# Retention inside the mixing steps of a two-block transformer kernel: the keys' rotary turn, the decay tables and one cast change engines

## The chip, the cores and the metric

The kernel runs on one core of one Trainium2 chip. The metric is the device time of one execution in microseconds; the time before is the median of three runs. The engines named below are PE (TensorE: matrix products and transposes), DVE (VectorE), ACT (ScalarE), POOL (GpSimd) and SP (SyncE, which issues the DMAs). They run side by side, each in the order of its own instruction list, and meet through semaphores: an instruction waits until a counter has reached a value, and raises another counter when it is done.

## The reference

Two blocks follow one another on an activation of 512 tokens by 1024 features. The change lies in the first one, which has 8 heads of windowed attention and 8 heads of bidirectional retention, 64 wide each, and after them an output projection and a gated feed-forward net.

```
rq = rope(rq); rk = rope(rk) * 64 ** -0.5        # rope: x * cos + quarter_turn(x) * sin, quarter_turn = concat(-x2, x1)
inner = (q k^T) * dmat      dmat[n, m] = exp(log_gamma * (n - m)) for m <= n, per head, chunks of 128
cross = (q * xi) @ state    state' = gamma^128 * state + (k * zeta)^T v
ret   = forward + backward (mirrored, with its own decays)
y_ret = silu(rg) * rms_norm(ret, ret_norm_w)     # per head
h     = h + concat(y_attn, y_ret) @ w_out
```

The second block (a feed-forward net, an mLSTM, forgetting attention, a merge and another feed-forward net) isn't touched.

## The kernel before

Activations lie feature by token: 128 features on the partitions, 512 tokens along the free dimension. Every large product is made of three products of 32-bit operands that have been cut into a high part (`whi`, `xh`, `yh`: the value cast to the product's format) and a low part (`wlo`, `xl`, `yl`: the rest). A weight slab of 128 output features is loaded by DMA to `raw`, cast by ACT to `whi` (`split`, L912), and DVE or POOL writes `wlo` (`weight_low`, L1449). PE then makes 8 x 3 products per slab (`slab`, L430), and waits before a slab's first product for its `wlo`.

The mixing part is four steps, `mixing_step(t)` with t = 0 to 3, one function for each of PE (L619), ACT (L1048) and DVE (L1706). A step takes one pair of attention heads through the windowed attention in four blocks b = 0 to 3, and between its pieces projects and computes one pair of retention heads. Steps 1 and 2 are a hardware loop on ACT and DVE. Nothing plans the order: it is the order in which the three functions are written.

In block b the attention does this: PE makes the next block's scores (L520) with a mask added by small bf16 products (L526, L529); DVE takes the row maxima (L1661) and negates them (L1663); ACT takes exponentials (L1014); DVE inverts the sum (L1673) and scales (L1675); PE transposes (L541); ACT copies to SBUF (L1021); PE multiplies with the values (L556). Beside it, PE's projections of a step fill four retention slabs: 0 queries, 1 keys, 2 values, 3 gate.

- *Queries' rotary turn* (`ret_turn_queries`, L1582): four DVE products of 32 partitions each write to the swapped block of 32 partitions, then `rraw * cos` and a subtraction.
- *Keys' rotary turn* (`ret_turn_keys`, L560, and `ret_rope_keys`, L1596): PE multiplies the keys with a permutation matrix `rot` into a PSUM bank (L564) after slab 2's first half, ahead of the transposes of block 3. DVE multiplies the bank with sin (L1553), the keys with cos (L1555), and adds to `rkf` (L1602). PE transposes `rkf` (L570), and DVE makes `kz` out of that (L1629).
- *Decay tables* (`ret_decay_logs`, L1678, DVE): two products of a distance matrix with the forward log decay (L1682), two products of a reset pattern with the chunk decay to `gpat` (L1686), two additions of the backward part (L1690). ACT takes the exponential of `band` in block 2 (L1027). `band` is used for the inner scores (L1636), `gpat` in the state scans (L1646, L1647).
- *The tail of the step before*: ACT takes the inverse root of the mean square (`ret_roots`, L944 and L946) in block 0. DVE norms and gates in block 1 (`ret_gated`, L1695 and L1697), and after the maxima of block 1 casts `ry` to `yh` (L1701) and writes the low part `yl` (`ret_out`, L1703).

At the end of a step ACT loads the table set for Silu (L1071), takes Silu of the gate (L1073) and the square (L1075), casts a slab and loads the set for exponential and logarithm (L1077); the next step's copies follow.

Of the kernel before, what the change touches and what calls it, by code (L numbers as in the profile page):

```python
# [9 lines left out]
ALU = mybir.AluOpType  # L10
ACT = mybir.ActivationFunctionType
# [4 lines left out]
P = 128  # L16
# [3 lines left out]
NB = S // P  # L20
DH = 64
# [7 lines left out]
AH = 8  # L29
# [15 lines left out]
TILE = {}  # L45
# [28 lines left out]
def build(nc, x_in, cols_in, const_in, rel_in, w_in, wd_in, ada_in, c_in, gates_in, out):  # L74
    ctx = ExitStack()
    with ctx:
# [5 lines left out]
        def sem(name):  # L82
            if name not in sems:
                sems[name] = ctx.enter_context(nc.semaphore(name))
            return sems[name]

        def primed(count):

            return count + 1
# [159 lines left out]
        QT = 1 + AH // 2  # L249
# [166 lines left out]
        def _(pe):  # L416
# [140 lines left out]
                                              start=j == 0, stop=j == hi - lo, skip_group_check=True)  # L557
                mm.then_inc(sem("values"), 2)

            def ret_turn_keys(t):  # L560

                pe.wait_ge(sem("evac1"), primed(t * 2 + (TILE["ret"] // 2 + 1)))
                pe.wait_ge(sem("rope_out"), primed(t * 2 + QT))
                nc.tensor.matmul(bank[4][:], rot[:], rraw[:, 1, :], start=True, stop=True).then_inc(sem("rope_rot"), 1)  # L564

            def ret_keys_turn(t):

                pe.wait_ge(sem("rope_out"), primed(t * 2 + (QT + 2)))
# [50 lines left out]
            def mixing_step(t, more=True):  # L619


                for b in range(NB):
                    win_turn(t, 2 * b)
                    win_turn(t, 2 * b + 1)
                    if b == 0:
                        win_scores(t, 1)
                    elif b + 1 < NB:
                        win_scores(t, b + 1, beside=lambda: win_values(t, b - 1))
                    else:
                        win_values(t, NB - 2)  # L630
                    if b == 1:
                        wide("ret", t, 4, 1, part=(0, 6))
                    elif b == 0:
                        if t > 0:
                            wide("ret", t, 4, 0, part=(0, 4))
                            ret_sum(t - 1)
                        wide("ret", t, 4, 0, part=(4, KC))
                    else:
                        for j, lo, hi in RET_BESIDE[b]:
                            wide("ret", t, 4, j, part=(lo, hi))  # L640
                    if b == 2:
                        ret_turn_keys(t)
                win_values(t, NB - 1)
                ret_keys_turn(t)
                ret_scores()
                pe.wait_ge(sem("evac0"), primed(t * 2 + (TILE["ret"] // 2 + 2)))
                transpose_values(vraw, bank[4], "vT")
                wide("ret", t, 4, 3, part=(0, 5))
                ret_states(t)
                ret_inner(t)  # L650
                if more:
                    win_scores(t + 1, 0)
                wide("ret", t, 4, 3, part=(5, KC))
                ret_cross(t)
# [250 lines left out]
        def _(act):  # L905
# [130 lines left out]
            def ret_key_decays():  # L1036

                for d in range(2):
# [2 lines left out]
                                         scale=rel[:, 4 * P + d:4 * P + d + 1]).then_inc(sem("ret_consts"), 1)  # L1041
                    nc.scalar.activation(gam[H, :], lg[H, d * RH:(d + 1) * RH], ACT.Exp, scale=float(P)).then_inc(sem("ret_consts"), 1)

            def ret_roots(t):
                act.wait_ge(sem("ret_ss"), t + 1)
                inverse_root("ret", t, bank[7][:], rr[:], DH)

            def mixing_step(t, more=True, tail=True):  # L1048
                n = SLAB["ret"]
                for b in range(NB):  # L1050
                    win_copy(t, 2 * b)
                    win_copy(t, 2 * b + 1)
                    if b + 1 < NB:
                        win_exps(t, 2 * b + 2)
                        win_exps(t, 2 * b + 3)
                    if b == 0 and tail:
                        ret_roots(t - 1)
                    if b == 1:
                        split(t, 4, n, 2, WC)
                    if b == 2:  # L1060
                        split(t, 4, n, 3, WC)
                        ret_bands(t)
                act.wait_ge(sem("values"), t * 8 + 8)
                nc.scalar.activation(chunk(yh, t * 2), bank[7][:], ACT.Copy).then_inc(sem("y_hi"), 1)
                split(t, 4, n, 4, WC)
                act.wait_ge(sem("vT"), t + 2)
                nc.scalar.activation(rvtok[:].rearrange("p b n -> p (b n)"), bank[4][:], ACT.Copy).then_inc(sem("vtok"), 1)
                if more:
                    win_exps(t + 1, 0)
                    win_exps(t + 1, 1)  # L1070
                act.preload_act_table(ACT.Silu)  # L1071
                act.wait_ge(sem("evac1"), primed(t * 2 + (TILE["ret"] // 2 + 2)))
                nc.scalar.activation(rsil[:], rsil[:], ACT.Silu).then_inc(sem("ret_sil"), 1)  # L1073
                act.wait_ge(sem("ret_values"), t + 1)
                nc.scalar.activation(rsq[:], bank[4][:], ACT.Square).then_inc(sem("ret_sq"), 1)  # L1075
                split(t, 4, n, 5, WC)
                act.preload_act_table_set("natural_log_exp_and_others")  # L1077
# [29 lines left out]
                mixing_step(i + 1)  # L1107
            mixing_step(AH // 2 - 1, more=False)
            ret_roots(AH // 2 - 1)


            def square_added(r, name, i, s, weight):
# [325 lines left out]
        def _(dve):  # L1438
# [151 lines left out]
            def ret_rope_queries(t):  # L1590

                V.tensor_tensor(rt[:, 1, :], rraw[:, 0, :], cos[:], ALU.mult).then_inc(sem("rope_part"), 1)
                dve.wait_ge(sem("rope_part"), t * 7 + (2 * QT + 5))
                V.tensor_tensor(rqf[:], rt[:, 1, :], rt[:, 0, :], ALU.subtract).then_inc(sem("rope_out"), 1)

            def ret_rope_keys(t, part):  # L1596

                if part < 2:
                    rope_part(t * 2 + (QT + 1), 1, 4, part, t + (2 * QT + 1))
                else:  # L1600
                    dve.wait_ge(sem("rope_part"), t * 7 + (2 * QT + 7))
                    V.tensor_tensor(rkf[:], rt[:, 0, :], rt[:, 1, :], ALU.add).then_inc(sem("rope_out"), 1)  # L1602

            def ret_tile(t, j):

# [72 lines left out]
            def ret_decay_logs(t):  # L1678

                bands = [band[:, e * P:(e + 1) * P] for e in range(2)]  # L1680
                for e in range(2):
                    V.tensor_scalar(bands[e], rel[:, 0:P], lg[:, bass.ds(t * 2 + e, 1)], None,  # L1682
                                    ALU.mult).then_inc(sem("decay_log"), 1)
                for e in range(2):
                    at = slice(e * NB * DH, (e + 1) * NB * DH)
                    V.tensor_scalar(gpat[:, at], rel[:, 4 * P + 2 + at.start:4 * P + 2 + at.stop], gam[:, bass.ds(t * 2 + e, 1)], None,  # L1686
                                    ALU.mult).then_inc(sem("ret_g"), 1)
                for e in range(2):
                    dve.wait_ge(sem("decay_log"), t * 4 + 2)
                    V.scalar_tensor_tensor(bands[e], rel[:, P:2 * P], lg[:, bass.ds(t * 2 + (RH + e), 1)], bands[e], ALU.mult,  # L1690
                                           ALU.add).then_inc(sem("decay_log"), 1)
# [5 lines left out]
                V.scalar_tensor_tensor(ry[:], ry[:], c1("ret_norm", t), rsil[:], ALU.mult, ALU.mult).then_inc(sem("ret_y"), 1)  # L1697

            def ret_out(t):
                dve.wait_ge(sem("ret_y"), t + 1)  # L1700
                V.tensor_copy(chunk(yh, t * 2 + 1), ry[:]).then_inc(sem("ret_y_hi"), 1)  # L1701
                dve.wait_ge(sem("ret_y_hi"), t + 1)
                V.tensor_tensor(chunk(yl, t * 2 + 1), ry[:], chunk(yh, t * 2 + 1).bitcast(F32),  # L1703
                                ALU.subtract).then_inc(sem("y_lo"), 1)

            def mixing_step(t, more=True, tail=True):  # L1706
                n = SLAB["ret"]
                for b in range(NB):
                    if b > 0:
                        win_scale(t, 2 * b)  # L1710
                        win_scale(t, 2 * b + 1)
                    if b == 1:
                        if tail:
                            ret_gated(t - 1)
                        ret_tile(t, 0)
                        weight_low(t, 4, n, 1)
                    if b == 2:
                        weight_low(t, 4, n, 2)
                        ret_turn_queries(t)
                    if b == 0 and not tail:  # L1720
                        ret_decay_logs(t)
                    if b + 1 < NB:
                        win_maxima(t, 2 * b + 2)
                        win_maxima(t, 2 * b + 3)
                    if b == 0 and tail:
                        ret_decay_logs(t)
                    if b == 1 and tail:
                        ret_out(t - 1)
                    if b == 2:
                        ret_rope_queries(t)  # L1730
                        ret_tile(t, 1)
# [525 lines left out]
```

## Time and profile before

| | |
|---|---|
| median of 3 runs | 1979.48 us (1979.2 to 1979.71) |
| the profiled execution's own time | 1979.13 us |
| its span | 1977.3 us |
| PE busy over the span | 1965.5 us (99%) |
| DVE busy | 854.6 us (43%) |
| ACT busy | 771.4 us (39%) |
| POOL busy | 610.5 us (31%) |
| the four mixing steps | about 57 to 217 us of the span |

The page tells the busy time of each engine, then the groups of instructions by line. A share over the span is a mean over stages that have different limits. Matmuls are pipelined, so that a PE row's duration is longer than its distance to the next row; the distance from start to start is the better measure there. The same holds for ACT and DVE to a lesser degree, by about 0.1 us an instruction. "Idle before" is the time in which an engine had nothing to do ahead of an instruction, with the instruction that released it.

### The profile page before, as it was taken

The page shows a single profiled execution, that of the slowest core. Times are in us where ns is not written, and L with a number is a line of the kernel's source. Part 1 is how long each engine was busy: PE and PEld are TensorE (multiplying, and loading weights), DVE is VectorE, ACT ScalarE, POOL GpSimd, SP SyncE. Part 2 cuts the span into 40 slices and gives each one's busy share as a digit, 9 for nine tenths or more (in the row PEclk, how much of TensorE's full clock was granted, in tenths as well). Part 3 has the DMA queues.
Part 4 walks back from the last instruction along what each step waited for, and adds up shares of the span by engine and source line. Part 5 has one row for each costly group of instructions (what it writes and reads, how often), then busy time and mean ns, then how long its engine had stood idle before and what let it go on. Part 6 is the DMA issues. An engine that isn't in the chain of part 4 may idle for free. (4 is left out here: it accounts for less than half of the span.)

```text
span 1977.3 us, 27474 instructions
## 1 busy us (share of the span) xinstructions
PE 1965.5 (99%) x9500; PEld 1581.9 (80%) x9500; DVE 854.6 (43%) x1337; ACT 771.4 (39%) x1199; POOL 610.5 (31%) x241
## 2 busy tenths in 40 slices
PE   9999999999999999999999999999999999999999
PEld 7777878888888888888878877777788888888887
DVE  6888663332224434342284445555221363222200
ACT  7444442222223322332266566666422343322211
POOL 0000124444432344444313330000344423444443
PEclk9999999999999999999999999999999999999999
DMA  4111245543332555552212222112233323333322
GB/s 167 54 54 54 78 147 200 191 149 99 102 102 78 191 192 191 195 181 96 90 57 83 74 75 61 58 53 64 65 98 95 103 76 100 102 95 95 109 90 98
DMA packets 56644, 210.76 MB, mean 107 GB/s; under 512 B 6288, under 2 KB 7056, under 8 KB 56592
## 3 DMA queue, kind: packets, MB, share of 16 engines
q1 hardware_dynamic: 56592, 210.08, 32.7%
q8 instruction: 31, 0.51, 0.1%
q14 instruction: 21, 0.17, 0.0%
HBM read 207.96 MB, written 2.10 MB: 106 GB/s over the span
## 5 line engine op out<-in xcount | busy, mean ns | idle before, releaser
L382 POOL TENSOR_TENSOR wlo<-raw,whi 128x1024 fp32r<-128x1024 f32 (+1 forms) x234 | 602.8, 2576 | 1277.8 <-ACT whi L912 1277.8
L430 PE MATMUL bank<-xh,whi 128*128 128x512 f32 x1688 | 668.3, 396 | 2.9 <-DVE qz L1956 1.4
L430 PE MATMUL bank<-xh,wlo 128*128 128x512 f32 x1688 | 657.9, 390 | 0.0
L430 PE MATMUL bank<-xl,whi 128*128 128x512 f32 x1688 | 657.4, 389 | 0.0
L912 ACT ACTIVATE whi<-raw 128x1024 fp32r<-128x1024 f32 (+1 forms) x298 | 330.6, 1109 | 618.6 <-PE bank L430 606.1
L430 PEld LDWEIGHTS bank<-xh,whi 128*128 128x128 f32 x1688 | 317.0, 188 | 82.7 <-issue 13.6
L430 PEld LDWEIGHTS bank<-xh,wlo 128*128 128x128 f32 x1688 | 316.8, 188 | 66.8
L430 PEld LDWEIGHTS bank<-xl,whi 128*128 128x128 f32 x1688 | 317.2, 188 | 64.3 <-issue 1.0
L430 PE MATMUL bank<-acth,whi 128*128 128x512 f32 x528 | 205.6, 389 | 0.3 <-POOL wlo L382 0.3
L430 PE MATMUL bank<-acth,wlo 128*128 128x512 f32 x528 | 205.4, 389 | 0.0
L430 PE MATMUL bank<-actl,whi 128*128 128x512 f32 x528 | 205.4, 389 | 0.0
L1848 DVE SCALAR_TENSOR_TENSOR adaw<-adaw,crow 128x1024 f32<-128x1024 f32 x72 | 104.5, 1451 | 198.8 <-DMA adaw<-ada_dram 198.8
L1813 DVE TENSOR_TENSOR aprod<-bank,gsil 128x512 f32<-128x512 f32 x63 | 43.6, 692 | 209.0 <-PE bank L430 209.0
L1138 ACT ACTIVATE gsil<-bank 128x512 f32<-128x512 f32 x60 | 35.9, 598 | 225.5 <-PE bank L430 225.5
L430 PEld LDWEIGHTS bank<-acth,whi 128*128 128x128 f32 x528 | 99.1, 188 | 22.2 <-issue 1.5
L430 PEld LDWEIGHTS bank<-acth,wlo 128*128 128x128 f32 x528 | 99.1, 188 | 20.5
L430 PEld LDWEIGHTS bank<-actl,whi 128*128 128x128 f32 x528 | 99.1, 188 | 20.4
L1841 DVE TENSOR_TENSOR actl<-aprod,acth 128x512 f32 (+1 forms) x66 | 96.5, 1462 | 28.6 <-ACT acth L1143 26.8
L1784 DVE SCALAR_TENSOR_TENSOR h<-bank,gat,h 128x512 f32 (+1 forms) x24 | 18.0, 751 | 187.2 <-PE bank L430 187.2
L1449 DVE TENSOR_TENSOR wlo<-raw,whi 128x1024 fp32r<-128x1024 f32 x60 | 73.4, 1223 | 31.4 <-ACT whi L912 30.8
L1455 DVE TENSOR_TENSOR ssum<-ssum,sqn 128x512 f32<-128x512 f32 x28 | 74.3, 2653 | 27.6 <-ACT sqn L940 27.6
L1661 DVE TENSOR_REDUCE stat<-bank 128x1 f32<-128x257 f32 (+5 forms) x96 | 47.2, 491 | 48.1 <-PE bank L801 42.8
(322 smaller groups left out, 1916.1 us busy)
## 6 DMA issues: line engine op xcount, KB each, us to landing
raw<-w_dram SPq DMA_DIRECT2D x250, 512.0 KB, 3.6
adaw<-ada_dram SPq DMA_DIRECT2D x72, 512.0 KB, 4.3
raw<-wd_dram SPq DMA_DIRECT2D x48, 704.0 KB, 4.1
h<-x_dram SPq DMA_DIRECT2D x4, 512.0 KB, 6.5
out_dram<-h SPq DMA_DIRECT2D x8, 256.0 KB, 3.5
rel<-rel_dram SPq DMA_DIRECT2D x1, 513.0 KB, 5.9
crow<-c_dram SPq DMA_DIRECT2D x1, 512.0 KB, 3.6
gates_raw<-gates_dram SPq DMA_DIRECT2D x1, 384.0 KB, 5.3
```

Of the source, the lines that this page charges most:

```text
L382: nc.gpsimd.tensor_tensor(wlo[:, s, 0:width], raw[:, s, 0:width], whi[:, s, 0:width].bitcast(F32), ALU.subtract).then_inc(sem("w_lo"), 1)
L430: mm = nc.tensor.matmul(proj[b][:], w[:, s, W], v[:, k, :], start=first and j == 0 and a == 0, stop=last and j == len(chunks) - 1 and a == ...
L912: nc.scalar.activation(whi[:, s, 0:width], raw[:, s, 0:width], ACT.Copy).then_inc(sem("w_hi"), 1)
L1138: nc.scalar.activation(gsil[:, jj, :], proj[0][:], ACT.Silu).then_inc(sem("evac0"), 1)
L1449: V.tensor_tensor(wlo[:, n % 2, 0:WC], raw[:, n % 2, 0:WC], whi[:, n % 2, 0:WC].bitcast(F32), ALU.subtract).then_inc(sem("w_lo"), 1)
L1455: V.tensor_tensor(ssum[:], ssum[:], sqn[:, k, :], ALU.add).then_inc(sem("ssum"), 1)
L1661: V.tensor_reduce(st[:, 0:1], bank[2 + k % 2][:, at:at + width], AX.X, ALU.max).then_inc(sem("rowmax"), 1)
L1784: V.scalar_tensor_tensor(chunk(h, m), proj[s][:], gate(m), chunk(h, m), ALU.mult, ALU.add).then_inc(sem(f"evac{s}"), 1)
L1813: V.tensor_tensor(aprod[:, jj, :], proj[1][:], gsil[:, jj, :], ALU.mult).then_inc(sem("evac1"), 1)
L1841: V.tensor_tensor(chunk(actl, j), aprod[:, jj, :], chunk(acth, j).bitcast(F32), ALU.subtract).then_inc(sem("act_lo"), 1)
L1848: V.scalar_tensor_tensor(W, W, 1.0, crow[:], ALU.mult, ALU.mult, accum_out=modc[:, bass.ds(i * 4 + (r0 + s), 1)]).then_inc(sem("ada_acc"), 1)
```

## The change

PE no longer makes the permutation product of the keys. DVE turns the keys as it turns the queries, with four products of 32 partitions, and subtracts in place of adding. The products with the forward log decays and with the chunk decays (six DVE instructions were there, four of them move) are made by ACT in a new function `ret_decays`, called in block 0 after the copies and ahead of the exponentials, as activations with a scale that is read per partition. DVE keeps the two additions, which now come after the maxima of block 0 in every step (in step 0 they came before them). The cast of `ry` to `yh` is made by ACT in a new function `ret_high`, called in block 1 after the exponentials and ahead of the slab's cast; DVE's low part waits for it.

```diff
-            def ret_turn_keys(t):
-                pe.wait_ge(sem("evac1"), primed(t * 2 + (TILE["ret"] // 2 + 1)))
-                pe.wait_ge(sem("rope_out"), primed(t * 2 + QT))
-                nc.tensor.matmul(bank[4][:], rot[:], rraw[:, 1, :], start=True, stop=True).then_inc(sem("rope_rot"), 1)
...
-                    if b == 2:
-                        ret_turn_keys(t)
...
+            def ret_decays(t):
+                if not isinstance(t, int) or t > 0:
+                    act.wait_ge(sem("ret_decayed"), t * 2)
+                    act.wait_ge(sem("ret_state"), t * 2)
+                for e in range(2):
+                    nc.scalar.activation(band[:, e * P:(e + 1) * P], rel[:, 0:P], ACT.Identity,
+                                         scale=lg[:, bass.ds(t * 2 + e, 1)]).then_inc(sem("decay_log"), 1)
+                for e in range(2):
+                    at = slice(e * NB * DH, (e + 1) * NB * DH)
+                    nc.scalar.activation(gpat[:, at], rel[:, 4 * P + 2 + at.start:4 * P + 2 + at.stop], ACT.Identity,
+                                         scale=gam[:, bass.ds(t * 2 + e, 1)]).then_inc(sem("ret_g"), 1)
+            def ret_high(t):
+                act.wait_ge(sem("ret_y"), t + 1)
+                nc.scalar.activation(chunk(yh, t * 2 + 1), ry[:], ACT.Copy).then_inc(sem("ret_y_hi"), 1)
...
                     win_copy(t, 2 * b)
                     win_copy(t, 2 * b + 1)
+                    if b == 0:
+                        act.wait_ge(sem("ret_consts"), 12)
+                        ret_decays(t)
                     if b + 1 < NB:
                         win_exps(t, 2 * b + 2)
                         win_exps(t, 2 * b + 3)
                     if b == 0 and tail:
                         ret_roots(t - 1)
+                    if b == 1 and tail:
+                        ret_high(t - 1)
...
             ret_roots(AH // 2 - 1)
+            ret_high(AH // 2 - 1)
...
             def ret_rope_keys(t, part):
-                if part < 2:
-                    rope_part(t * 2 + (QT + 1), 1, 4, part, t + (2 * QT + 1))
+                if part == 0:
+                    dve.wait_ge(sem("rope_out"), primed(t * 2 + (QT + 1)))
+                    dve.wait_ge(sem("evac1"), primed(t * 2 + (TILE["ret"] // 2 + 1)))
+                    for q in range(4):
+                        R, O = slice(q * 32, q * 32 + 32), slice((q ^ 1) * 32, (q ^ 1) * 32 + 32)
+                        V.tensor_tensor(rt[O, 0, :], rraw[R, 1, :], sin[R, :], ALU.mult).then_inc(sem("rope_part"), 1)
+                elif part == 1:
+                    V.tensor_tensor(rt[:, 1, :], rraw[:, 1, :], cos[:], ALU.mult).then_inc(sem("rope_part"), 1)
                 else:
-                    V.tensor_tensor(rkf[:], rt[:, 0, :], rt[:, 1, :], ALU.add).then_inc(sem("rope_out"), 1)
+                    V.tensor_tensor(rkf[:], rt[:, 1, :], rt[:, 0, :], ALU.subtract).then_inc(sem("rope_out"), 1)
...
             def ret_out(t):
-                dve.wait_ge(sem("ret_y"), t + 1)
-                V.tensor_copy(chunk(yh, t * 2 + 1), ry[:]).then_inc(sem("ret_y_hi"), 1)
                 dve.wait_ge(sem("ret_y_hi"), t + 1)
```

The rest of the diff adjusts the counts of `rope_part` (10 a step in place of 7) and takes the four products out of DVE's `ret_decay_logs`.

## Rows read from the trace of the kernel before

**Rows 1.** The page: busy us (share of the span) xinstructions, by engine

```profile
PE 1965.5 (99%) x9500; PEld 1581.9 (80%) x9500; DVE 854.6 (43%) x1337; ACT 771.4 (39%) x1199; POOL 610.5 (31%) x241
```

**Rows 2.** Windows: stretch, its us, busy (instructions) of each engine, clock, DMA

```profile
57.00:217.00 160.00, 159.54 (x1042) 120.70 (x1041) 134.37 (x277) 71.72 (x145) 0.00 (x0) 1.00 0.17 53
```

**Rows 3.** Waits of PE, 57 to 217 us: us in total, times, longest

```profile
PE bank L564 <- DVE rraw L1608: 0.3, 1, 0.3
```

**Rows 4.** Timeline of PE in step 2: start us, us, line, out<-in

```profile
144.58 0.22 PE L529 MATMUL bank<-leb,identb 128*128 128x128 bf16 x1
144.74 0.50 PE L430 MATMUL bank<-xh,whi 128*128 128x512 f32 x1
...
155.77 1.13 PE L564 MATMUL bank<-rraw,rot 128*128 128x512 f32 x2
156.73 0.60 PE L541 MATMUL bank<-ident,prob 128*128 128x128 f32 x4
157.26 0.88 PE L556 MATMUL bank<-pT,vtok 128*64 128x128 f32 x12
```

**Rows 5.** Timeline of ACT: ahead of step 0, then step 2

```profile
51.09 0.68 ACT L1033 ACTIVATE xi<-rel,lgp 128x128 f32<-128x128 f32 x2
...
138.30 0.66 ACT L1021 ACTIVATE pT<-bank 128x256 f32<-128x256 f32 x2
138.84 0.59 ACT L1014 ACTIVATE prob<-bank,stat 128x385 f32<-128x385 f32 x1
...
140.69 0.63 ACT L946 ACTIVATE rr<-rr 128x512 f32<-128x512 f32 x1
...
146.26 0.58 ACT L1014 ACTIVATE prob<-bank,stat 128x385 f32<-128x385 f32 x1
...
146.83 1.05 ACT L912 ACTIVATE whi<-raw 128x1024 fp32r<-128x1024 f32 x1
```

**Rows 6.** Timeline of DVE: steps 0 and 1, step 2, step 3 [idle before]

```profile
59.10 0.61 DVE L1690 SCALAR_TENSOR_TENSOR band<-rel,lg,band 128x128 f32<-128x128 f32 x2
...
104.62 0.56 DVE L1661 TENSOR_REDUCE stat<-bank 128x1 f32<-128x385 f32 x1 [0.24 <-PE bank L529]
...
139.55 0.16 DVE L1673 RECIPROCAL stat<-stat 128x1 f32<-128x1 f32 x1 [0.61 <-ACT prob L1014]
...
143.47 1.22 DVE L1449 TENSOR_TENSOR wlo<-raw,whi 128x1024 fp32r<-128x1024 f32 x1
144.72 0.56 DVE L1661 TENSOR_REDUCE stat<-bank 128x1 f32<-128x385 f32 x1
...
146.07 0.15 DVE L1663 TENSOR_SCALAR stat<-stat 128x1 f32<-128x1 f32 x1
146.22 0.43 DVE L1701 CAST yh<-ry 128x512 f32 x1
146.77 0.69 DVE L1703 TENSOR_TENSOR yl<-ry,yh 128x512 f32 x1
...
149.68 2.83 DVE L1588 TENSOR_TENSOR rt<-rraw,sin 32x512 f32<-32x512 f32 x4
...
156.28 0.35 DVE L1675 TENSOR_SCALAR prob<-prob,stat 128x256 f32<-128x256 f32 x1
157.02 0.69 DVE L1553 TENSOR_TENSOR rt<-bank,sin 128x512 f32<-128x512 f32 x1 [0.39 <-PE bank L564]
...
158.95 1.22 DVE L1449 TENSOR_TENSOR wlo<-raw,whi 128x1024 fp32r<-128x1024 f32 x1
...
162.38 1.29 DVE L1629 TENSOR_TENSOR kz<-bank,zeta 128x512 f32<-128x512 f32 x2 [0.57 <-PE bank L570]
...
184.87 0.56 DVE L1661 TENSOR_REDUCE stat<-bank 128x1 f32<-128x385 f32 x1 [0.20 <-issue]
```

**Rows 7.** ACT with a per-partition scale: durations min/median/max ns, first and last start

```profile
L1033 ACT ACTIVATE xi<-rel,lgp x8: 387/388/403, 37.1 to 51.4; 128x128 f32<-128x128 f32 x8
L950 ACT ACTIVATE xh<-h,col x16: 705/708/727, 8.5 to 259.7; 128x512 fp32r<-128x512 f32 x10, - x6
```

More of the change, by code:

```diff
@@ L1592, in ret_rope_queries @@
                 V.tensor_tensor(rt[:, 1, :], rraw[:, 0, :], cos[:], ALU.mult).then_inc(sem("rope_part"), 1)
-                dve.wait_ge(sem("rope_part"), t * 7 + (2 * QT + 5))
+                dve.wait_ge(sem("rope_part"), t * 10 + (2 * QT + 5))
                 V.tensor_tensor(rqf[:], rt[:, 1, :], rt[:, 0, :], ALU.subtract).then_inc(sem("rope_out"), 1)
             def ret_rope_keys(t, part):
-                if part < 2:
-                    rope_part(t * 2 + (QT + 1), 1, 4, part, t + (2 * QT + 1))
-                else:
-                    dve.wait_ge(sem("rope_part"), t * 7 + (2 * QT + 7))
-                    V.tensor_tensor(rkf[:], rt[:, 0, :], rt[:, 1, :], ALU.add).then_inc(sem("rope_out"), 1)
+                if part == 0:
[6 more added lines that the diff above has]
+                    V.tensor_tensor(rt[:, 1, :], rraw[:, 1, :], cos[:], ALU.mult).then_inc(sem("rope_part"), 1)
+                else:
+                    dve.wait_ge(sem("rope_part"), t * 10 + (2 * QT + 10))
+                    V.tensor_tensor(rkf[:], rt[:, 1, :], rt[:, 0, :], ALU.subtract).then_inc(sem("rope_out"), 1)
             def ret_tile(t, j):
@@ L1681, in ret_decay_logs @@
                 for e in range(2):
[L1682 to L1688, printed above, removed]
                     dve.wait_ge(sem("decay_log"), t * 4 + 2)
@@ L1719, in mixing_step @@
                         ret_turn_queries(t)
-                    if b == 0 and not tail:
-                        ret_decay_logs(t)
                     if b + 1 < NB:
@@ L1724, in mixing_step @@
                         win_maxima(t, 2 * b + 3)
-                    if b == 0 and tail:
+                    if b == 0:
                         ret_decay_logs(t)
```

## The prediction

> **What bounds the kernel now.** The page's busy shares come first: TensorE (PE) is busy 99% of the span, VectorE (DVE) 43% and ScalarE (ACT) 39% [rows 1]. Read alone, they say that work taken off PE is time won and that work given to the others is free. The change touches only the four mixing steps, about 57 to 217 us, so I asked for that stretch alone: PE 159.5 of 160 us busy, DVE 134.4 (84%), ACT 71.7, GpSimd nothing [rows 2]. DVE there is nearly as full as PE, and the waits of PE there come to 0.3 us [rows 3]. The clock is 1.00 throughout, 2.4 GHz, and is no part of the argument.
>
> A full PE with a nearly full DVE asks for margins. I followed the step from 137 to 177 us row by row.
> - PE starts projection slab 1 of the step at 144.74, 0.16 us after the mask product before it, where such rows follow each other by 0.06 [rows 4]. The slab waits for wlo, which DVE writes from 143.47 for 1.22 us, to 144.69 [rows 6]. So PE is already waiting, by about 0.1 us.
> - Two transposes of softmax weights need `prob` scaled by DVE. The second scale before them ends at 156.28 + 0.35 = 156.63 [rows 6]; PE comes to the transposes at 156.73, and only because the permutation product stood ahead of them from 155.77 [rows 4].
> - What sets DVE's time before 143.47 is ACT. ACT makes two copies from 138.30, exponentials from 138.84, two roots, the second from 140.69 for 0.63 us [rows 5]. DVE sat idle 0.61 us for the exponential [rows 6].
> So there is a loop through one step: ACT copies, exponentials, roots; DVE gating, wlo, maxima, scales, rotary parts, kz, decays, scans, next step's scales, rsil; ACT's Silu, square, table load, next copies. A step takes 40.1 us (144.72 - 104.62, the same row of two steps [rows 6]) by either, which is why PE shows as busy and the others as idle here and there.
>
> **The change part by part, for one middle step.**
> 1. *The product goes.* PE's two passes hold it from 155.77 to 156.73, 0.96 us [rows 4]; four steps give 3.8 us if nothing is late. What is late next is the scale at 156.63: taking out the product can bring the transposes forward only to about 156.7. The gain is near nothing as DVE stands, and less once DVE moves back.
> 2. *Decay logs and state decays move to ACT*, after the copies and ahead of the exponentials. Removing them from DVE wins nothing on the path: DVE went on to wait 0.61 us for the exponential after them [rows 6]. On ACT they are four activations with a per-partition scale. A 128-column one takes 0.39 us, and two take 0.68 us together, so the second starts 0.29 us after the first [rows 7, 5]. No row has 256 columns with such a scale; the 512-column one takes 0.71 [rows 7], so 0.39 + (0.71 - 0.39)/3 = 0.50, less the same 0.10 overlap, 0.40. Sum 2 x 0.29 + 2 x 0.40 = 1.38 us. Bounds: all four end to end, 2 x 0.39 + 2 x 0.50 = 1.78; at best 0.25 each, 1.0, because even the copies from PSUM with 256 columns follow each other by (138.84 - 138.30)/2 = 0.27 [rows 5]. I take 1.38, which is nearest to the 128-column rows. Queued behind it are two exponentials and two roots, and DVE's scales, gating, query tile and wlo wait for these. All slip by 1.38 in steps 1, 2 and 3. In step 0 ACT has time before its first maxima, and nothing slips from this.
>    The two remaining log additions (0.61 us a pair in step 0 [rows 6]) come after the maxima. In steps 1 to 3 they lie in the wait for the exponential. In step 0 they push the scales back; I count 0.2.
> 3. *The output's high cast moves to ACT*, behind the exponentials that follow the second maximum. Before, DVE ends that maximum's negation at 146.07 + 0.15 = 146.22, casts (0.43), and starts the low part at 146.77, 0.55 later [rows 6]. Now ACT starts the exponential 0.04 after the negation (146.26), spends 0.57 to 146.83 on it [rows 5], then some 0.63 on the cast (the second root, with as many columns from SBUF, takes that [rows 5]), then 0.05 for the signal: 1.29. DVE stands idle meanwhile, and everything behind it waits: +0.75 a step. Bounds: 0.55 if the cast is as short as DVE's own 0.43 [rows 6]; 1.0 if ACT is itself late. It is paid three times; in step 3 I allow 0.9, an estimate, since DVE's rows there stand closer together. After the last step it falls in PE's first output slabs and costs nothing.
> 4. *The slip meets slack.* DVE waited 0.24 us in step 1, about 0.1 in step 2 (wlo's next row comes 1.25 after it, not 1.14) and 0.20 in step 3 for PE's scores at the maxima [rows 6], with a little dispatch beside; this goes first: -0.7 in all.
> 5. *The keys' quarter turn.* Before, from the last scale's end to kz is 162.38 - 156.63 = 5.75 us, which holds 0.39 waiting for the product, then vraw's and kz's waits for PE [rows 6]. Now: four 32-partition products, 2.86 (the queries' from 149.68 take 2.83 [rows 6]); cosine part and sum, 158.95 - 157.02 = 1.93 less the 0.60 of the old sine product, 1.33; wlo 1.14 (its 1.22 less the overlap), vraw 0.60: 5.93. The waits shrink away and cover 1.5 of the addition; +0.2 a step is left. Below: 0 if dispatch is tighter. Above: 0.6, if PE reaches the keys' transposes before rkf is done. By my times rkf ends 0.3 to 0.4 us ahead of PE, since PE is itself late.
>
> So the loop grows by 1.38 + 0.75 + 0.2 - 0.1 = 2.2 us per middle step, and PE, which has no work to put there, waits twice: about 1.4 us ahead of slab 1, and again ahead of the transposes that the product used to cover.
>
> **Sum.** Step 0: +0.4 (0.2 logs, 0.2 keys). Steps 1 and 2: +1.9 (more slack at the maxima) and +2.2. Step 3: 1.38 + 0.9 - 0.3 = +2.0 up to the last scale. There PE picks up: it starts the values 0.63 after the scale's end before (157.26 against 156.63 [rows 4, 6]) and 0.32 after it now, -0.3; behind it PE's own work of step 3 is the longer. Total +6.2. After the mixing steps PE takes the delay along unchanged, since nothing later was waiting for time. The profiled execution took 1979.13 us (span 1977.3); 1979.13 + 6.2 = 1985.3, and the median of the runs is 0.35 above the profiled one, so **1985.5 us**.
>
> Here the Trainium skill speaks against me. Perfetto Trace Analysis, Identifying the Most-Contended Engine, says that the engine with the highest occupancy is the one to relieve; relieved PE, loaded DVE and ACT at 43% and 39%, would be a gain. The same page's Optimization Strategy says that regimes differ and that gaps in the regime count; this trace agrees with that part, with DVE at 84% in the stretch [rows 2]. ScalarE: Activation LUTs, Rules for kernel authors, gives about 0.3 us plus 0.83 ns per element for an activation, by which the four would take 1.8 us and the sum would be 7.5; the row's 0.29 from start to start speaks for overlap and so for less.
>
> **Rivals.**
> - *PE bound as the page reads (faster).* Place: the product. The additions all lie in DVE's and ACT's idle time, and PE gives back 4 x 0.95 + 0.3 of waits: 1979.1 - 4.1 = 1975.0. It decides if DVE is ready with the scales a microsecond before PE in each step. For it: busy 99%. Against: 156.63 against 156.73, and the wlo of 144.69.
> - *ACT's four pieces are hidden.* If the exponentials turned out to have slack, 3 x 1.38 goes and 2.1 is left (cast and keys): 1981.5, within the noise of no change. Against: DVE idle for the exponential, 0.61.
> - *The keys come late as well.* If rkf ends after PE arrives, about 0.5 a step on top, 2.0 over four: 1987.5. For it: the margin is only 0.3.
>
> **How the numbers follow.** My forecast 0.70, keys late 0.10, hidden pieces 0.12, PE bound 0.08. The forecast's own range is 1983.8 (pieces 1.0 and cast 0.55, three times) to 1987.5 (1.78 and 1.0). To leave out no more than 2 in 10 the range reaches a little toward the hidden case and up to the late keys: 1982.5 to 1988.0. Within 0.2% of before is what a measurement can't tell from no change: 3.96 us, up to 1983.4. Slower by more takes nearly all of the forecast and the late keys, 0.79; same the hidden pieces and a rest, 0.13; faster 0.08.
>
> **What would show it.** PE's row L564 gone, eight instructions fewer. In steps 1 to 3: PE waiting 1 to 1.7 us for wlo (L1449) ahead of slab 1, and 1.2 us for DVE's scale ahead of the transposes; exponentials 1.4 us later after the table load; DVE waiting 0.7 us for ACT's cast; the middle steps 42.0 to 42.3 us apart instead of 40.1; no wait at the keys' transposes. Wrong would be: PE without waits, steps of 39.1 us, or a step that grows by under 1 us.

## The result, and the profile after

The changed kernel takes 1986.44 us (median of 7 runs, 1985.9 to 1986.55) against 1979.48 (1979.2 to 1980.12): ratio 1.0034, 95% interval 1.0024 to 1.0044. That is 7.0 us slower; 1985.5 was forecast.

The page after, busy time by engine:

```profile
PE 1964.5 (99%) x9492; PEld 1580.6 (80%) x9492; DVE 858.8 (43%) x1329; ACT 779.0 (39%) x1219; POOL 610.4 (31%) x241
```

The shares are those of [rows 1] to the digit: PE 99%, DVE 43%, ACT 39%. PE has 8 products less. Nothing on this line tells a reader that the kernel became slower. The waits of PE in the mixing steps, 57 to 225 us, do (us in total, times, longest):

```profile
PE bank L541 <- DVE prob L1697: 4.2, 6, 1.3
PE bank L430 <- DVE wlo L1465: 4.0, 3, 1.4
```

They stand against the 0.3 us of [rows 3], at the two places that the forecast named: the transposes of the softmax weights wait for VectorE's scales, and slab 1 waits for its `wlo`. In the middle step, PE's timeline after:

```profile
149.00 0.50 PE L430 MATMUL bank<-xh,whi 128*128 128x512 f32 x1 [1.38 <-DVE wlo L1465]
...
161.21 0.90 PE L541 MATMUL bank<-ident,prob 128*128 128x128 f32 x4 [1.26 <-DVE prob L1697]
162.04 0.88 PE L556 MATMUL bank<-pT,vtok 128*64 128x128 f32 x12
...
166.38 0.66 PE L564 MATMUL bank<-ident,rkf 128*128 128x128 f32 x4
```

Before, the product filled PE's time ahead of these transposes [rows 4]. Now there is idle time of 1.26 us there, more than the product's 0.96. ACT's timeline after, same step:

```profile
141.19 0.66 ACT L1013 ACTIVATE pT<-bank 128x256 f32<-128x256 f32 x2
141.74 0.69 ACT L1042 ACTIVATE band<-rel,lg 128x128 f32<-128x128 f32 x2
142.32 0.90 ACT L1046 ACTIVATE gpat<-rel,gam 128x256 f32<-128x256 f32 x2
143.12 0.57 ACT L1006 ACTIVATE prob<-bank,stat 128x385 f32<-128x385 f32 x1
...
150.39 0.58 ACT L1006 ACTIVATE prob<-bank,stat 128x385 f32<-128x385 f32 x1
150.87 0.19 ACT L1006 ACTIVATION_READ_ACCUMULATOR prob<-bank,stat 128x1 f32 x1
150.96 0.62 ACT L1052 ACTIVATE yh<-ry 128x512 f32 x1
```

From the first decay piece to the exponential are 143.12 - 141.74 = 1.38 us; in [rows 5] the exponential followed the copies at once. DVE's timeline after:

```profile
142.58 0.61 DVE L1705 SCALAR_TENSOR_TENSOR band<-rel,lg,band 128x128 f32<-128x128 f32 x2 [2.30 <-ACT band L1042]
143.81 0.16 DVE L1695 RECIPROCAL stat<-stat 128x1 f32<-128x1 f32 x1 [0.62 <-ACT prob L1006]
...
147.72 1.22 DVE L1465 TENSOR_TENSOR wlo<-raw,whi 128x1024 fp32r<-128x1024 f32 x1
148.86 0.55 DVE L1683 TENSOR_REDUCE stat<-bank 128x1 f32<-128x385 f32 x1
...
150.20 0.15 DVE L1685 TENSOR_SCALAR stat<-stat 128x1 f32<-128x1 f32 x1
151.77 0.69 DVE L1716 TENSOR_TENSOR yl<-ry,yh 128x512 f32 x1 [1.41 <-ACT yh L1052]
...
161.26 0.35 DVE L1697 TENSOR_SCALAR prob<-prob,stat 128x256 f32<-128x256 f32 x1
161.65 2.83 DVE L1619 TENSOR_TENSOR rt<-rraw,sin 32x512 f32<-32x512 f32 x4
164.51 0.69 DVE L1621 TENSOR_TENSOR rt<-rraw,cos 128x512 f32<-128x512 f32 x1
165.24 0.69 DVE L1624 TENSOR_TENSOR rkf<-rt 128x512 f32<-128x512 f32 x1
...
167.58 1.28 DVE L1651 TENSOR_TENSOR kz<-bank,zeta 128x512 f32<-128x512 f32 x2
```

DVE idles 1.41 us for ACT's cast, where it spent 0.55 with its own [rows 6]. The waits at the first product of sines and at kz are gone: from the scales on DVE runs without a gap, and it is what the others wait for.

**A ruler for the mixing steps.** For each run I take the start of the first transposes of values ahead of step 0 (L486) and the starts of the four products of squares at the tails of the steps (PE's row that reads `rsq` with the full `blk`). They cut the stretch into four steps. Before: 57.62, 98.48, 138.58, 178.68, 214.83; after: 58.08, 98.98, 141.41, 183.82, 221.80. One of these rows after, and one of before (columns as in the timelines):

```profile
183.82 1.02 PE L611 MATMUL bank<-rsq,blk 128*128 128x512 f32 x2
```
```profile
98.48 1.02 PE L617 MATMUL bank<-rsq,blk 128*128 128x512 f32 x2
```

The lengths in us:

| run | step 0 | 1 | 2 | 3 | mixing | against before | median time |
|---|---|---|---|---|---|---|---|
| before | 40.86 | 40.10 | 40.09 | 36.15 | 157.21 | | 1979.5 to 1979.7 |
| changed | 40.90 | 42.43 | 42.41 | 37.98 | 163.72 | +6.51 | 1986.44 |
| no_product | 40.61 | 39.89 | 39.88 | 35.97 | 156.34 | -0.87 | 1978.70 |
| turn_alone | 40.61 | 40.23 | 40.23 | 35.95 | 157.01 | -0.20 | 1979.13 |
| decays_alone | 41.12 | 41.15 | 41.37 | 37.31 | 160.95 | +3.74 | 1983.69 |
| cast_alone | 40.82 | 40.97 | 40.96 | 37.04 | 159.79 | +2.58 | 1982.02 |
| turn_and_decays | 40.89 | 41.58 | 41.54 | 37.11 | 161.12 | +3.91 | 1983.66 |
| turn_and_cast | 40.61 | 41.11 | 41.09 | 36.84 | 159.65 | +2.44 | 1981.97 |
| late_decays | 40.71 | 41.11 | 41.10 | 36.87 | 159.78 | +2.57 | 1982.36 |
| early_cast | 40.91 | 41.11 | 41.14 | 36.83 | 159.99 | +2.78 | 1982.60 |
| turn_early_cast | 40.59 | 39.81 | 39.77 | 35.68 | 155.85 | -1.36 | 1978.47 |
| both_moves_late_early | 40.67 | 40.29 | 40.29 | 36.01 | 157.27 | +0.06 | 1979.90 |
| turn_early_cast_pool | 44.03 | 41.25 | 41.25 | 39.08 | 165.61 | +8.40 | 1986.51 |
| product_early_cast_pool | 42.42 | 41.28 | 41.25 | 37.49 | 162.45 | +5.24 | 1985.64 |

Of the 7.0 us, 6.5 are made in the mixing steps, 0.04 in step 0 and the rest in steps 1 to 3. The profiled execution came into them 0.46 us later than before; the transfers of `x` took 7.0 us to land against 6.5 (medians of four), and that start varies from 57.6 to 59.5 us over the profiled executions, also where nothing ahead of it was changed. So the lengths are the better measure of a mechanism, and the medians of the time.

### The profile page after: what moved, and what is told of

The parts are those of the page before. It is cut to its first block and busy times, and to the rows that moved or that the text cites. A ratio compares the mean times of both kernels' runs of the same rounds, so it can differ in the third digit from the quotient of the medians.

```text
span 1984.5 us, 27471 instructions
## 1 busy us (share of the span) xinstructions
PE 1964.5 (99%) x9492; PEld 1580.6 (80%) x9492; DVE 858.8 (43%) x1329; ACT 779.0 (39%) x1219; POOL 610.4 (31%) x241
```

## The experiments

**The product alone.** Is PE the bound, as its 99% say? Edit of the kernel before: no product, and an instruction of the same length in place of the one that read it. The keys stay unturned in this kernel.

```diff
-                    if b == 2:
-                        ret_turn_keys(t)
...
-                if part < 2:
-                    rope_part(t * 2 + (QT + 1), 1, 4, part, t + (2 * QT + 1))
+                if part == 0:
...
+                    V.tensor_tensor(rt[:, 0, :], rraw[:, 1, :], sin[:], ALU.mult).then_inc(sem("rope_part"), 1)
```

> The kernel before without the permutation product: VectorE multiplies the unturned keys with sin in one 128-partition product in its place, so this part of the computation is left out and VectorE's work keeps its length. Loop theory: the product only covers the wait for the softmax scales; PE comes to the transposes a microsecond early and waits there for the second scale. VectorE's own wait of 0.3 to 0.4 us for the product goes. Change -0.3 us a step, -1.2 in all: 1978.3. PE-bound rival: 4 x 0.95 and the 0.3 of waits are given back, -4.1: 1975.4.

Measured: 1978.70 against 1979.47 (ratio 0.9996, 0.9987 to 1.0005), mixing -0.87. Four products of 0.96 us are gone, and less than a quarter of their time comes back. PE's timeline of this run at the place:

```profile
116.93 0.90 PE L541 MATMUL bank<-ident,prob 128*128 128x128 f32 x4 [0.77 <-DVE prob L1671]
```

The idle time that the product covered is now visible. The PE-bound rival, which asked for 1975.4, falls. Whether the product alone gives anything at all isn't shown by the times, whose interval holds 1.

**Each part alone.** The three parts of the change, each put by itself into the kernel before. They are the pieces of the diff shown above.

> The kernel before with only the keys' turn moved to VectorE (product gone, four 32-partition products added). Loop theory: +0.2 us a step on VectorE's side, taken up by the 0.6 us of slack at the maxima: within 0.4 us of before, 1979.1 to 1979.9. PE-bound rival: -3 to -4 us, 1976. Late-keys rival: PE waits for rkf, +0.5 a step, 1981.5.

Measured: 1979.13, ratio 0.9999 (0.9989 to 1.0008), mixing -0.20. The longer turn costs VectorE what the vanished waits give it. PE waits 1.8 us for the scales in the four steps instead of making products.

> The kernel before with only the decay logs and state decays moved to ScalarE. Loop theory: 1.38 us ahead of the exponentials and roots in steps 1 to 3, less 0.7 of slack at the maxima: +3.4 to +3.6, 1983.0. Rival (ScalarE at 39% has room, pieces hidden): within 0.5 of before.

Measured: 1983.69 against 1979.47, ratio 1.0021 (1.0012 to 1.003), mixing +3.74. The rival with hidden pieces falls.

> The kernel before with only the cast of ry to yh moved to ScalarE. Loop theory: VectorE waits 0.75 us longer in steps 1 to 3, less 0.7 of slack at the maxima: +1.6 to +1.8, 1981.2. Rival (a cast off VectorE is a gain of 0.55 a step, or hidden): 1977.8 to 1979.5.

Measured: 1982.02, ratio 1.0013 (1.0004 to 1.0022), mixing +2.58, which is more than the 1.7 expected. VectorE's timeline of this run, in steps 1 and 3, shows two things:

```profile
104.81 0.56 DVE L1669 TENSOR_REDUCE stat<-bank 128x1 f32<-128x385 f32 x1 [0.25 <-PE bank L529]
...
106.16 0.15 DVE L1671 TENSOR_SCALAR stat<-stat 128x1 f32<-128x1 f32 x1
107.74 0.69 DVE L1709 TENSOR_TENSOR yl<-ry,yh 128x512 f32 x1 [1.42 <-ACT yh L1047]
...
186.79 0.56 DVE L1669 TENSOR_REDUCE stat<-bank 128x1 f32<-128x385 f32 x1 [0.21 <-issue]
```

The wait for the cast is 1.42 us, so the step costs 0.87 and not 0.75. And the slack at the maxima, 0.24 us in step 1 and 0.20 in step 3 before [rows 6], is still 0.25 and 0.21. I had it absorb the first of the delay. The cast's wait lies behind the maxima of its own step, and in the next step the scores come from a PE that is late by as much: from PE's product of squares to these maxima steps 2 and 3 take what they took before, within 0.02 us.

**Two parts together.**

> The changed kernel with the cast of ry back on VectorE. Loop theory: the cast's wait of 1.3 us in place of 0.55 goes in steps 1 to 3, about 2.4 less than the changed kernel: 1984.0. If the cast on ScalarE were free or a gain in company of the others: 1986.4 or more.

> The changed kernel with the decay logs and state decays back on VectorE, where they lie in its wait for the exponential. Loop theory: three times 1.38 less, 1986.4 - 4.2: 1982.2, near the sum of turn alone and cast alone (1981.7). Rival (the pieces cost nothing): 1986.4.

Measured: 1983.66 (turn_and_decays, ratio 1.0021) and 1981.97 (turn_and_cast, 1.0012), mixing +3.91 and +2.44. Taking the cast out of the changed kernel gives back 6.51 - 3.91 = 2.6 us, taking the decays out 6.51 - 2.44 = 4.1 us. The three parts alone sum to -0.20 + 3.74 + 2.58 = 6.12 of the 6.51: the parts add, as they do if they lie one behind the other on one loop. Decays and cast without the turn were not run.

**Place or engine: the decays.** The four activations stay on ScalarE and move behind the roots; VectorE's log additions follow the maxima of block 1.

```diff
-                    if b == 0:
-                        act.wait_ge(sem("ret_consts"), 12)
-                        ret_decays(t)
...
                     if b == 0 and tail:
                         ret_roots(t - 1)
+                    if b == 0:
+                        act.wait_ge(sem("ret_consts"), 12)
+                        ret_decays(t)
...
-                    if b == 0:
+                    if b == 1:
                         ret_decay_logs(t)
```

> The changed kernel with the same four activations on ScalarE, made after the roots instead of ahead of the exponentials; VectorE's two log additions come after the maxima of block 1, in the wait for the cast. Loop theory: it is the place and not the engine that costs, so this equals the kernel without them on ScalarE: 1982.2. Rival (the four activations cost their 1.4 us anywhere on ScalarE): 1986.4.

Measured: 1982.36 (ratio 1.0014, 1.0005 to 1.0023), mixing +2.57, steps of 41.11 and 41.10 against 41.11 and 41.09 of turn_and_cast. ScalarE's timeline of this run:

```profile
100.88 0.63 ACT L938 ACTIVATE rr<-rr 128x512 f32<-128x512 f32 x1
101.42 0.68 ACT L1042 ACTIVATE band<-rel,lg 128x128 f32<-128x128 f32 x2
102.00 0.89 ACT L1046 ACTIVATE gpat<-rel,gam 128x256 f32<-128x256 f32 x2
104.71 0.87 ACT L1013 ACTIVATE pT<-bank 128x384 f32<-128x384 f32 x2 [1.82 <-PE bank L556]
```

The same instructions with the same durations cost nothing here: ScalarE waits for PE behind them anyway. VectorE's two additions moved in the same edit, but they lie in a wait in both kernels: in the changed one VectorE still waits 0.6 us for the exponential behind them, here 0.75 us for the cast. It was the place.

**Place or engine: the cast.** In the changed kernel `ret_high` moves ahead of block 1's copies.

```diff
                 for b in range(NB):
+                    if b == 1 and tail:
+                        ret_high(t - 1)
                     win_copy(t, 2 * b)
...
-                    if b == 1 and tail:
-                        ret_high(t - 1)
```

> The changed kernel with ScalarE's cast of ry made at the start of block 1, ahead of the copies, where ScalarE waits 1.8 us for PE, instead of after block 1's exponentials. Loop theory: VectorE no longer waits 1.4 us before the low part; 3 x 1.2 to 1.4 less: 1982.5. Rival (the cast's wait is covered by others, or the cast delays the copies on which PE waits): 1985.5 to 1987.

Measured: 1982.60 (ratio 1.0015, 1.0006 to 1.0024), mixing +2.78, so 3.7 below the changed kernel. VectorE's low part now follows the last negation without a wait:

```profile
107.62 0.16 DVE L1685 TENSOR_SCALAR stat<-stat 128x1 f32<-128x1 f32 x1
107.79 0.69 DVE L1716 TENSOR_TENSOR yl<-ry,yh 128x512 f32 x1
```

This run differs from turn_and_decays only in the engine that casts, and is 1.1 us shorter: 1982.60 (1982.11 to 1983.20) against 1983.66 (1983.18 to 1984.28), mixing 159.99 against 161.12. In this place the cast on ScalarE is a small gain, while behind the exponentials it was a loss of 2.6.

**Both moves together.**

> The changed kernel with both moves: the four decay activations after the roots, the cast ahead of block 1's copies. Each move alone gave back about 4 us. Loop theory: the cast's wait, in which the two log additions were hidden in late_decays, is gone, so the additions (0.53 us a step) come onto VectorE's path: 1978.0 plus 3 to 4 x 0.53 = 1979.3. If the gains simply add, 1986.4 - 4.0 - 3.8 = 1978.6.

Measured: 1979.90, ratio 1.0 (0.9991 to 1.0009), mixing +0.06. The gains of the two moves in mixing, 3.94 and 3.73, would make 7.67; together they are 6.45, so 1.2 is lost, of the 1.6 to 2.1 expected for the additions. In late_decays the two log additions filled the wait for the cast; with the cast early there is no such wait, and they stand on the path:

```profile
107.15 0.15 DVE L1685 TENSOR_SCALAR stat<-stat 128x1 f32<-128x1 f32 x1
107.36 0.62 DVE L1705 SCALAR_TENSOR_TENSOR band<-rel,lg,band 128x128 f32<-128x128 f32 x2
107.89 0.69 DVE L1716 TENSOR_TENSOR yl<-ry,yh 128x512 f32 x1
```

**The version that this points to.** The decay tables go back to VectorE, ahead of its wait for the exponential where they are free; the cast stays on ScalarE, early; the turn stays on VectorE. It is turn_and_cast with the edit of early_cast.

> The keys' turn on VectorE, the cast on ScalarE at the start of block 1 ahead of the copies, the decay tables on VectorE as before. Loop theory: VectorE loses the 0.55 us of its cast a step and nothing is put ahead of it, turn alone (1979.2) - 1.6 = 1977.6. Rival (PE's order bounds this now, or the cast early costs the copies): 1979 or more.

Measured: 1978.47 against 1979.69, ratio 0.9992 (0.9983 to 1.0001), mixing -1.36, steps of 39.8. It is clearly faster than the changed kernel. That it beats the kernel before is not shown by its times, whose interval reaches 1; the profile's steps are 0.3 us shorter each. The gain expected over turn_alone was 1.6; mixing shows 1.16, the medians 0.7. PE's waits fall to 0.3 us in the list of waits of this run, and yet PE isn't the bound: a step without the product would be at most 39.1 us by PE alone (40.1 less 0.96), and these are 39.8. What is left hides inside groups of rows that the list doesn't count:

```profile
156.19 0.39 PE L430 MATMUL bank<-xh,wlo 128*128 128x512 f32 x1
156.70 0.90 PE L541 MATMUL bank<-ident,prob 128*128 128x128 f32 x4
157.53 0.88 PE L556 MATMUL bank<-pT,vtok 128*64 128x128 f32 x12
```

The transposes start 0.51 us after the last product of the slab, where others follow it by 0.24, and from them to the values are 0.83 us, against 0.53 in [rows 4]. Each is about 0.3 us of waiting for the scales.

**GpSimd as a way out.** Slab 3's low part moves from VectorE to the idle GpSimd, with the turn on VectorE, and again with the product on PE.

```diff
+            for t in range(AH // 2):
+                n = SLAB["ret"] + 4 * t + 3
+                pool.wait_ge(sem("w_lo"), primed(n))
+                pool.wait_ge(sem("w_hi"), n + 1)
+                nc.gpsimd.tensor_tensor(wlo[:, n % 2, 0:WC], raw[:, n % 2, 0:WC], whi[:, n % 2, 0:WC].bitcast(F32),
+                                        ALU.subtract).then_inc(sem("w_lo"), 1)
...
-                weight_low(t, 4, n, 3)
```

> As turn_early_cast, and the low part of weight slab 3 in each step is made by GpSimd, which is idle in these steps, instead of VectorE. Loop theory: another 1.1 us a step leaves VectorE's chain until PE itself is the longer one: 39.1 us a step, 1975 to 1976.3. Rival (GpSimd and VectorE slow each other, or GpSimd's 2.6 us makes the slab late): 1978 or more.

> As turn_early_cast_pool, but with the keys' permutation product on PE as before. It tells what the product costs once VectorE has room. Loop theory: PE is the longer one here with 40.0 us a step, 1978.3 to 1978.8, 2.5 to 3.5 above the version without the product. If VectorE's chain still bounds both, the two are within 1 us.

Measured: 1986.51 (ratio 1.0034, 1.0022 to 1.0046) and 1985.64 (1.0028, 1.0018 to 1.0038). The loop theory had taken the transfer of work as free, and missed by ten microseconds. GpSimd's and VectorE's timelines of the first of them:

```profile
118.27 2.35 POOL L400 TENSOR_TENSOR wlo<-raw,whi 128x1024 fp32r<-128x1024 f32 x1 [40.51 <-ACT whi L910]
```
```profile
118.61 2.15 DVE L1687 TENSOR_SCALAR prob<-prob,stat 128x256 f32<-128x256 f32 x1
120.69 0.15 DVE L1685 RECIPROCAL stat<-stat 128x1 f32<-128x1 f32 x1
120.87 0.35 DVE L1687 TENSOR_SCALAR prob<-prob,stat 128x256 f32<-128x256 f32 x1
```

VectorE's scale takes 2.15 us where the same instruction 2 us later takes 0.35; it ends at 120.76, 0.14 after GpSimd's at 120.62. In all four steps of both runs it is this instruction that meets GpSimd's, and it takes 2.15 to 2.17 us each time. It is the one on which PE waits (in the first run 8.2 us in four times, the longest 2.1; in the second 4.5, the longest 1.1). The Trainium skill (SBUF — State Buffer, SBUF: two separate sides) tells that GpSimd and VectorE share a port pair as an exclusive lock, which the instruction that starts first can hold for its whole length; here GpSimd's started 0.34 us before VectorE's, and the 2.15 agrees. So what the product costs once VectorE has room isn't told by this pair: both have middle steps of 41.25 to 41.28, set by the blocked scale. It stays open.

Steps 0 and 3 of the first run are longer still, by 3.4 us each against turn_early_cast, where the middle steps are longer by 1.45. Part of that is PE's clock. The windows around these places tell it (columns as in [rows 2]):

```profile
78.00:84.50 6.50, 6.48 (x34) 4.74 (x36) 4.72 (x8) 0.66 (x2) 0.00 (x0) 0.74 0.27 81
203.00:212.00 9.00, 8.72 (x59) 6.45 (x60) 6.72 (x13) 2.20 (x4) 0.06 (x1) 0.81 0.18 60
```
```profile
77.96 0.90 PE L547 MATMUL bank<-ident,prob 128*128 128x128 f32 x4 [2.07 <-DVE prob L1687]
78.79 1.49 PE L562 MATMUL bank<-pT,vtok 128*64 128x128 f32 x12
...
80.81 0.63 PE L436 MATMUL bank<-xl,whi 128*128 128x512 f32 x1
81.23 0.63 PE L436 MATMUL bank<-xh,wlo 128*128 128x512 f32 x1
...
84.15 0.66 PE L562 MATMUL bank<-pT,vtok 128*64 128x128 f32 x8
```

The granted clock was 1.00 elsewhere in the steps, and 0.74 and 0.81 in these two windows, so that for a part of each it was the lower of its levels, 1.2 GHz. The products start 0.42 us apart there instead of 0.23, and from the values at 78.79 to the next at 84.15 are 5.36 us, against 3.75 in turn_early_cast: 1.6 us, and as much in step 3. PE had waited 2.1 us for the blocked scale just before, in both. It waited as long in steps 1 and 2, where the clock stayed at 1.00; in the second run, with waits of 1.1 us, it stayed at 1.00 in all four. So these runs don't tell what decides it. The profiled execution is the slowest of its kernel (1987.69, mean clock 0.998); the one with a mean clock of 1.000 took 1986.27, so the clock is the smaller part of the loss.

## Why the prediction was right

- *What bounds the kernel.* Right: the loop through ACT and DVE, hidden behind PE's 99%. no_product shows it, and both waits of PE appeared at the named rows, 1.38 and 1.26 us long (1.4 and 1.2 were forecast).
- *1, the product gives next to nothing.* Right: -0.87 in mixing with nothing else changed, of 3.8.
- *2, the decays, 1.38 a step ahead of the exponentials.* The piece measured 1.38 to the hundredth. That the two 256-column ones would take 0.40 each was worked out from neighbours, and the rows bear it out: 143.12 - 142.32 = 0.80. Alone it lengthened mixing by 3.74, and it makes up 4.1 of the changed kernel's 6.51; 3 x 1.38 is 4.1.
- *3, the cast, +0.75 a step.* The mechanism was right. The wait is 1.42 and not 1.29, so the term is 0.87; it makes up 2.6, where 2.4 was forecast. The cast itself took 0.62, where 0.63 was forecast. Too small was the hand-over: the cast ends at 150.96 + 0.62 = 151.58 and DVE starts at 151.77, 0.19 later, where I had put 0.05 without a row for it.
- *4, slack of 0.7 that goes first.* Right for the changed kernel. From the start of slab 1's `wlo` to the maxima were 1.46, 1.25 and 1.42 us in steps 1, 2 and 3 before, and 1.13, 1.14 and 1.14 after (148.86 - 147.72 is the second): 0.72 together. It was wrong to count on it for the cast alone, where all of it stayed and 2.6 came out instead of 1.7. (The steps of the sum take off 0.4, 0.1 and 0.3, which is 0.8 and not 0.7.)
- *5, the keys, +0.2 a step.* From the last scale's end to kz are 167.58 - 161.61 = 5.97, 5.93 were forecast. `rkf` ends at 165.93, 0.45 ahead of PE's transposes at 166.38: no wait there, and the late-keys rival falls. From the last scale to the end of the step are +0.16 us in steps 1 and 2, and -0.21 in step 3, where PE picks up; +0.2 and -0.3 were forecast. By itself the turn came to -0.20 over the four steps: turn_alone's way from the start of the last scale to kz is 0.2 longer as well (6.32 against 6.10), and its middle steps are 0.13 longer, but steps 0 and 3 are 0.25 and 0.20 shorter.
- *The sum.* Middle steps of 42.4 against my 42.0 and 42.3; step 0 +0.04 against +0.4; step 3 +1.8 against +1.7 (2.0 up to the last scale, less 0.3). Together 6.5 against 6.2, by terms that miss in both directions, and that the total came so near is in part luck: steps 1 to 3 cost 0.7 more than forecast, and the 0.4 of step 0 didn't come. The 0.7 are 0.2 of the cast and 0.4 at the head of the steps, from PE's product of squares to DVE's first reciprocal, which became longer by 1.64, 1.43 and 1.44 us and not by 1.38. Most of the 0.26 more in step 1 is the other side of its slack: before, this head was 0.77 us long in step 1 and 0.97 in step 2, so DVE came to the maxima of step 1 with 0.2 more to wait. After the change the heads are alike (2.41 and 2.40), and the 0.2 of slack that the forecast took off in step 1 was given back there. The last addition is off as well: 1979.13 + 6.2 + 0.35 is 1985.7, not 1985.5; the measured 1986.44 is 0.8 above that. Between the 6.5 us of the profiles and the 7.0 of the medians lie 0.2 in PE's time behind the mixing steps and about 0.25 that I can't place.

The rule of the most-contended engine (the Trainium skill, Perfetto Trace Analysis, Identifying the Most-Contended Engine), taken over the whole span, gave the wrong sign here: PE at 99% was relieved, DVE at 43% and ACT at 39% were loaded, and the time rose by 7.0 us. That section also says that for TensorE the share of matmul busy time is not a good measure, and to use the share of weight loads among others; here it is 80% before and after, and tells as little.

## What to carry to other kernels

An engine that is busy 99% of the time may still be paced by another: before taking work from it, look at what ends just ahead of its next instruction, and by how many tenths of a microsecond. When work moves to an engine with idle time, its place in that engine's list decides its price: the same four activations cost 4 us ahead of the exponentials and nothing 2.4 us later, and one cast cost 2.6 us behind the exponentials and gained 1.1 ahead of the copies. Where an instruction can be hidden in a wait, removing that wait elsewhere makes it visible, so gains of two moves must be run together.

## What the runs showed of the hardware that I had not expected

A GpSimd `tensor_tensor` of 128x1024 (2.35 us) held up a VectorE `tensor_scalar` of 128x256 from SBUF to SBUF that started 0.34 us after it, until it was done: 2.15 us in place of 0.35, in each of four steps and in both kernels. Moving 1.1 us of work a step to the idle engine cost 8 us in all (1986.51 against 1978.47).

In the profile of the first of these two kernels the granted clock went to its lower level in two stretches, each right behind a wait of PE of 2.1 us, at a cost of 1.6 us each. Two other waits of that length in the same execution had no such sequel.
